# Who rounds the weights: ScalarE and VectorE with six slots in the feed-forward stages, and the conditioning summed on VectorE

### What is the reference?

```python
def modulate(x, g, shift, scale):
    return rms_norm(x, g) * (1.0 + scale[:, None, :]) + shift[:, None, :]

def add_branch(x, y, g, gate, weight):
    return x + weight * gate[:, None, :] * rms_norm(y, g)

def swiglu(h, w_gate, w_up, w_down):
    return (jax.nn.silu(h @ w_gate) * (h @ w_up)) @ w_down

def forward(x, c, w, past):
    for l in range(DEPTH):
        mod = (jax.nn.silu(c) @ w['ada_w'][l] + w['ada_b'][l]).reshape(B, 3, 3, D_MODEL)
        x = ffn_sublayer(x, w, mod, l, 0, 0)
        h = modulate(x, w['norm_pre'][l, 1], mod[:, 1, 0], mod[:, 1, 1])
        y, st = mixer_ab(h, w, ...) if l % 2 == 0 else mixer_gdn(h, w, ...)
        x = add_branch(x, y, w['norm_post'][l, 1], mod[:, 1, 2], 1.0)
        x = ffn_sublayer(x, w, mod, l, 2, 1)
```

### What does the change do?

The high part of a unit is made by ScalarE, by a Copy with fp32r output (`split_high`, L1134 of the kernel after). The low part is made by VectorE in the feed-forward stages (L1580) and by GpSimd in the mixer stages (L558). `w_hi` and `w_lo` have six slots in the feed-forward stages (four more lie at the end of the arena) and two in the mixers. `w_split` counts VectorE's units, `w_split_pool` GpSimd's. The conditioning reads `ada_w` transposed, one tile of 128 outputs by 1024 inputs at a time, and VectorE makes each output by one multiply and sum along the row against a broadcast row of `silu(c)`, twice for two tokens (L1592, into `mod` itself); the rows of `c` lie in the arena and are loaded and put through Silu twice, at the head and again behind the attention. The 128 tiles behind the head go 12, 10 and 10 to a block of ffn0, ffn1 and ffn2. The head makes 16 tiles where it made 24 (8 on VectorE, 8 on TensorE) and loads 512 KB for a tile; `x` is loaded first. The loops are written out, and the memset of `y` goes (the first block copies where it added).

```diff
+ADA_HEAD = 2 * KD
+ADA_RING = 4
+ADA_IN_BLOCK = (12, 10, 10, 0)
+RING, RING_MIXER = 6, 2
...
+    for n in range(UNITS):
+        name = stage_of(n)
+        ffn = name.startswith("ffn")
+        s = (n - 2 * FIRST[name]) % (RING if ffn else RING_MIXER)
+        slots.append(s)
+        before.append(held.get(s))
+        held[s] = n
+        rank.append(done[ffn])
+        done[ffn] += 1
...
+        w_hi = sb("w_hi", [P, RING_MIXER, D], F32R)
...
+        w_hi_more = nc.alloc_sbuf_tensor_at("w_hi_more", [P, RING - RING_MIXER, D], F32R, offset=ring_at)
+        w_lo_more = nc.alloc_sbuf_tensor_at("w_lo_more", [P, RING - RING_MIXER, D], F32R,
+                                            offset=ring_at + 4 * (RING - RING_MIXER) * D)
...
+            for n in range(0, UNITS, 2):
+                if n >= 4:
+                    wait_split(sp, n - 3)
+                sp.dma_start(raw[:, n // 2 % 2], io["w_stream"][n // 2]).then_inc(w_loaded[n // 2 % 2], 16)
...
-            def split_unit(s, u, n):
-                pool.tensor_tensor(w_hi[:, u], raw[:, s, u], one_col[:].broadcast_to([P, D]), ALU.mult)\
-                    .then_inc(w_rounded, 1)
+            def split_low(n):
                 pool.wait_ge(w_rounded, n + 1)
-                pool.tensor_tensor(w_lo[:, u], raw[:, s, u], w_hi[:, u].bitcast(F32), ALU.subtract)\
-                    .then_inc(w_split, 1)
+                pool.tensor_tensor(lo_of(n), raw[:, n // 2 % 2, n % 2], hi_of(n).bitcast(F32), ALU.subtract)\
+                    .then_inc(w_split_pool, 1)
...
-                add_branch(n)
+            split_lows("ab_in", 0, RING_MIXER)
+            add_branch(0)
+            split_lows("ab_in", RING_MIXER, 2 * AB_PAIRS)
+            split_lows("ab_out", 0, 2 * OUT_PAIRS)
+            add_branch(1)
+            add_branch(2)
+            split_lows("gdn_in", 0, RING_MIXER)
+            add_branch(3)
+            split_lows("gdn_in", RING_MIXER, 2 * GDN_PAIRS)
+            split_lows("gdn_out", 0, 2 * OUT_PAIRS)
+            add_branch(4)
+            add_branch(5)
...
-            def ada_total(c, parts, part):
-
-                pe.wait_ge(ada_used, 2 * KD * (c + 1))
-                products = [(t, g) for t in range(parts * ADA_HALF // P) for g in range(2)]
-                n = len(products) // 4
-                for t, g in products[part * n:(part + 1) * n]:
-                if part == 3:
-                    mm.then_inc(ada_turned, 1)
...
+            def product_step(n, k, hi, lo):
+                u = n % 2
+                for b in range(2):
+                    w = slice(k * P, (k + 1) * P)
+                    t = slice(b * HT, (b + 1) * HT)
+                    for i, (a, m) in enumerate(((hi_of, hi), (hi_of, lo), (lo_of, hi))):
+                        mm = pe.matmul(psum[:, 2 * u + b, 0:HT], a(n)[:, w], m[:, k, t],
+                                       start=(k == 0 and i == 0), stop=(k == KD - 1 and i == 2))
+                if k == KD - 1:
+                    mm.then_inc(unit_done, 1)
...
+            def unit(n, hi, lo, ready=None):
+
+                wait_split(pe, n)
+                pe.wait_ge(bank_free[n % 2], n // 2 + 1)
...
+            def ffn(f, name, n_pre):
+                for kb in range(KB):
+                    first = 2 * FIRST[name] + kb * 3 * KD
+                    if kb == 0:
+                        first_pair(first, h_hi, h_lo, lambda k: pe.wait_ge(h_ready, KD * n_pre + k + 1))
+                    for n in range(first + 2 * (kb == 0), first + 2 * KD):
+                        unit(n, h_hi, h_lo)
+                    for m in range(KD):
+                        unit(first + 2 * KD + m, hid_hi, hid_lo,
+                             None if m else lambda k: pe.wait_ge(hid_ready, KD * (KB * f + kb) + k + 1))
...
+        def ahead(n):
+            for m in (n + RING - 1, n + RING):
+                if m < UNITS and (in_ffn(m) or m - 2 * FIRST[stage_of(m)] < RING_MIXER):
+                    yield m
...
+            def split_high(n):
+                act.wait_ge(w_loaded[n // 2 % 2], 16 * (n // 4 + 1))
+                if HELD_BY[n] is not None:
+                    act.wait_ge(unit_done, HELD_BY[n] + 1)
+                act.activation(hi_of(n), raw[:, n // 2 % 2, n % 2], ACT.Copy).then_inc(w_rounded, 1)
+
+            def ada_load(t):
+
+                if t - ADA_RING >= ADA_HEAD:
+                    act.wait_ge(ada_used, ada_use(t - ADA_RING))
+                act.dma_start(ada_w[:, t % ADA_RING], io["ada_t"][t]).then_inc(ada_loaded[t % ADA_RING], 16)
+
...
+            def condition_rows(times):
+                act.dma_start(c_rows, bass.AP(io["c_rows"].tensor, 0, [[0, P], [D, 2], [1, D]])).then_inc(c_rows_loaded, 16)
+                act.wait_ge(c_rows_loaded, 16 * times)
+                act.activation(c_rows, c_rows, ACT.Silu).then_inc(c_rows_ready, 1)
...
+            def ffn(f, name):
+                for pair in range(FIRST[name], FIRST[name] + FFN_PAIRS - KD // 2):
+                    n, j = 2 * pair, (pair - FIRST[name]) % (FFN_PAIRS // KB)
+                    t = ada_tile.get(pair, ADA_TILES) + ADA_RING - 1
+
+                    if t < ADA_TILES and (f or t < ADA_HEAD + KB * ADA_IN_BLOCK[0]):
+                        ada_load(t)
+                    if j < KD:
+                        act.wait_ge(unit_done, n + 1)
                         act.activation(split(silu[:, j % 2]), halves(0), ACT.Silu).then_inc(bank_free[0], 1)
+                    for m in ahead(n):
+                        split_high(m)
...
+                act.dma_start(ada_second[k], io["ada_k"][k]).then_inc(ada_second_loaded[k], 16)
+                if k == 0:
+                    act.wait_ge(c_loaded, 16)
+                    act.activation(c_t[:], c_t[:], ACT.Silu).then_inc(c_ready, 1)
+                    condition_rows(1)
+                act.dma_start(ada_first[k], io["ada_t"][k]).then_inc(ada_first_loaded[k], 16)
+            act.wait_ge(x_loaded, 16)
+            squares(0, x)
             act.wait_ge(in_loaded, 16 * N_IN)
-            squares(0, x)
             rsqrt_mean(0)
+            for t in range(ADA_HEAD, ADA_HEAD + ADA_RING - 1):
+                ada_load(t)
+            for n in range(RING_MIXER):
+                split_high(n)
...
+            for n in range(RING_MIXER, RING - 1):
+                split_high(n)
+            ffn(0, "ffn0")
+            y_squares(1, lambda k: y_evacuated("ffn0", k))
...
+                split_high(2 * n0 + m + RING_MIXER)
...
+            def out_evacuated(name, k):
+
+                split_high(2 * FIRST[name] + k + RING_MIXER)
+                act.wait_ge(bank_free[k % 2], FIRST[name] + k // 2 + 2)
...
             rsqrt_mean(3)
+            for n in range(RING_MIXER, RING - 1):
+                split_high(2 * FIRST["ffn1"] + n)
+            condition_rows(2)
+            for t in range(ADA_HEAD + KB * ADA_IN_BLOCK[0], ADA_HEAD + KB * ADA_IN_BLOCK[0] + ADA_RING - 1):
+                ada_load(t)
...
                 act.activation(split(conv_in[:, m % 2, CW - 1:]), halves(b), ACT.Copy)
                 act.activation(conv_s[:, m, CW - 1:], psum[:, b + 1, HT - TS:HT], ACT.Copy)\
                     .then_inc(bank_free[m % 2], 1)
+                split_high(2 * n0 + m + 2 + RING_MIXER)
...
             rsqrt_mean(9)
+            act.wait_ge(state_stored, 16 * 9)
+            for n in range(RING_MIXER, RING - 1):
+                split_high(2 * FIRST["ffn3"] + n)
...
+            def ada_sums(t, w, used, before):
...
                 for g in range(2):
...
+                    dve.scalar_tensor_tensor(w if g else ada_junk, w, 1.0, c_rows[:, g], ALU.mult, ALU.mult,
+                                             accum_out=mod[:, t, g:g + 1]).then_inc(used, 1)
+
+            def ada_step(t):
+                dve.wait_ge(ada_loaded[t % ADA_RING], 16 * ((t - ADA_HEAD) // ADA_RING + 1))
+                ada_sums(t, ada_w[:, t % ADA_RING], ada_used, ada_use(t - 1))
...
+                    q, first = KD * (KB * f + kb), FIRST[name] + kb * (FFN_PAIRS // KB)
                     for j in range(KD):
...
+                        n = 2 * (first + j)
+                        low, later = (list(ahead(n)) + [None, None])[:2]
+                        if low is not None and in_ffn(low):
+                            split_low(low)
+                        if n // 2 in ada_tile:
+                            ada_step(ada_tile[n // 2])
...
-                        dve.wait_ge(bank_free[1], n + 2)
+                        if later is not None and in_ffn(later):
+                            split_low(later)
```

390 lines of the change are left out of this document (175 added, 215 removed).

### What did one profiled run look like?

The page is one execution under the profiler, slowest core; times in us unless marked ns, Lnnn a source line. Parts: engine busy times, 40 slices in busy tenths (PEclk is TensorE's granted clock), DMA queues, the critical chain, the costliest instruction groups (busy, mean ns, idle before and its releaser), DMA issues.

```text
span 3966.7 us, 63424 instructions
## 1 busy us (share of the span) xinstructions
PE 3697.3 (93%) x26506; PEld 3441.6 (87%) x26506; DVE 1991.0 (50%) x2200; ACT 580.2 (15%) x1157; POOL 2197.0 (55%) x956
## 2 busy tenths in 40 slices
PE   6999999899999899999899999989889997999997
PEld 3999999778567899999789999978878777999997
DVE  5734636549533737356553443566765335322334
ACT  2000000321332200000210000042132123000001
POOL 3767767556003567667666777756600005777775
PEclk9999999899789999999899999989999658999998
DMA  5333323243001324223122232212300001222221
GB/s 204 136 108 111 136 101 118 78 107 131 7 22 43 106 97 144 106 106 140 64 95 101 105 113 100 101 56 75 79 9 1 1 1 54 85 87 93 85 85 65
DMA packets 80752, 342.75 MB, mean 86 GB/s; under 512 B 13960, under 2 KB 17544, under 8 KB 50936
## 3 DMA queue, kind: packets, MB, share of 16 engines
q1 hardware_dynamic: 36976, 248.02, 17.6%
q10 hardware_dynamic: 43656, 93.04, 7.3%
HBM read 329.93 MB, written 11.11 MB: 86 GB/s over the span
## 4 chain that ended last, share of the span: by engine, by line
PE 74%; issue 12%; POOL 6%; DVE 5%; ACT 2%; ACTq 1%; POOLq 0%; DVEq 0%
PE psum L578 61%; POOL w_lo L494 3%; POOL w_hi L491 2%; PE psum L562 2%; DVE arena L1532 1%; PE psum L1001 1%; PE psum L983 1%; PE psum L943 1%; PE psum L955 1%; PE psum L1004 1%; PE psum L1002 1%; PE psum L958 1%; ACTq L1141 1%; PE psum L545 1%; PE psum L616 1%
## 5 line engine op out<-in xcount | busy, mean ns | idle before, releaser
L491 POOL TENSOR_TENSOR w_hi<-raw,one_col 128x1024 fp32r<-128x1024 f32 x464 | 934.7, 2014 | 1682.9 <-PE psum L600 829.4
L578 PE MATMUL psum<-h_hi,w_hi 128*128 128x272 f32 x5120 | 1489.5, 291 | 21.9 <-POOL w_lo L494 16.1
L578 PE MATMUL psum<-h_hi,w_lo 128*128 128x272 f32 x5120 | 1481.5, 289 | 0.0
L578 PE MATMUL psum<-h_lo,w_hi 128*128 128x272 f32 x5120 | 1477.8, 289 | 0.0
L494 POOL TENSOR_TENSOR w_lo<-raw,w_hi 128x1024 fp32r<-128x1024 f32 x464 | 1221.2, 2632 | 36.4
L578 PEld LDWEIGHTS psum<-h_hi,w_hi 128*128 128x128 f32 x5120 | 965.2, 189 | 43.1 <-issue 42.0
L578 PEld LDWEIGHTS psum<-h_lo,w_hi 128*128 128x128 f32 x5120 | 965.4, 189 | 0.2 <-issue 0.2
L578 PEld LDWEIGHTS psum<-h_hi,w_lo 128*128 128x128 f32 x5120 | 964.5, 188 | 0.0
L578 PE MATMUL psum<-hid_hi,w_hi 128*128 128x272 f32 x2048 | 607.4, 297 | 0.6
L578 PE MATMUL psum<-hid_hi,w_lo 128*128 128x272 f32 x2048 | 600.1, 293 | 0.0
L578 PE MATMUL psum<-hid_lo,w_hi 128*128 128x272 f32 x2048 | 598.0, 292 | 0.0
(11 more groups left out here) (284 smaller groups left out, 3328.3 us busy)
## 6 DMA issues: line engine op xcount, KB each, us to landing
raw<-in_w_stream SPq DMA_DIRECT2D x232, 1024.0 KB, 4.8
arena<-in_ada_w ACTq DMA_DIRECT2D x72, 768.0 KB, 5.6
arena<-in_ada_w ACTq DMA_DIRECT2D x32, 384.0 KB, 4.3
spare<-in_ada_w ACTq DMA_DIRECT2D x5, 768.0 KB, 16.9
rel_spread<-arena ACTq DMA_DIRECT2D x1, 3072.0 KB
spare_h<-in_ada_w ACTq DMA_DIRECT2D x3, 768.0 KB, 15.7
x<-in_x_t SPq DMA_DIRECT2D x1, 2176.0 KB, 18.6
out_y_t<-x SPq DMA_DIRECT2D x1, 2176.0 KB, 7.0
```

The source lines that it names most:

```text
L491: pool.tensor_tensor(w_hi[:, u], raw[:, s, u], one_col[:].broadcast_to([P, D]), ALU.mult)\
L578: mm = pe.matmul(psum[:, 2 * u + b, 0:HT], a[:, u, w], m[:, k, t], start=(k == 0 and i == 0), stop=(k == KD - 1 and i == 2))
```

### How fast was the old version?

| what | value |
|---|---|
| median of 3 runs (lowest to highest) | 3966.67 us (3966.28 to 3976.24) |
| profiled execution, first to last instruction | 3966.7 us |
| granted TensorE clock, mean over the span | 0.937 of full |
| busy share: PE, PEld, DVE, ACT, POOL | 93%, 87%, 50%, 15%, 55% |
| matmuls and as many weight loads | 26506 |
| DMA | 342.75 MB, 86 GB/s mean |

### Did it help?

Faster: a run takes 3.3% less time than it did.

The changed kernel takes 3837.2 us (median of 4 runs, 3836.57 to 3839.62) against 3966.48 before: a ratio of 0.9672, 95% interval 0.9658 to 0.9685. The forecast was 3832. The profiled execution has a span of 3835.8 us, so its trace can be laid beside that of before, stage by stage.

What follows compares the result with a forecast made beforehand. TensorE was taken as the bound, slowed by conditioning in ffn0 to ffn2. Terms -137.6 - 3 - 23 - 9 + 4.5 + 8 + 28 - 2.5 = -134.6 from 3966.7 gave 3832 us, range 3812 to 3852.

Steps and rivals of the forecast that it cites:

- What bounds the kernel: Whole kernel: TensorE bounds it; all four feed-forward stages should run at ffn3's pace, -137.6 us.
- The cause in the feed-forward stages: ffn0 to ffn2: conditioning costs the time, by TensorE's one-column sums and VectorE's steps beside GpSimd; 137.6 us together.
- So waits explain little: Feed-forward matmuls of L578: only 21.9 us of waits in the whole run, so TensorE's time per unit matters.
- The head: Before ffn0: normalising starts at 47 us instead of 70.59, +7 of it work behind the last tile; -23 us.
- Stage ends: Five stage ends: the sum of squares' last step gets faster with GpSimd idle, 1.9 us each; -9 us.
- Start of ffn1: Between ab_out and ffn1: roundings, c rows, Silu, Squares and table loads one after another on ScalarE; +4.5 us.
- ab_in: In ab_in: a rounding delays the Relu that releases TensorE's third score product, nine times 0.9; +8 us.
- gdn_in: In gdn_in: rounding and low part behind a wait, 3.5 us in seven turns, plus 3.5 for lower clock; +28 us.
- VectorE was no bound: Rival, feed-forward: VectorE becomes the bound with low parts of 5.3 us, deciding from 3.8; above 4200 us; chance 0.03.
- Written-out code: Rival, unrolled loops: code reaches TensorE too slowly, 0.05 to 0.35 us a unit; 3850 to 3966 us; chance 0.05.
- The mixers did wait: Against a rival that the mixers don't wait, so 8 + 28 us fall away: 3796 us; chance 0.12.
- the rival with longer waits: Mixers: lower clock after every gdn_in gap, slower lows, ScalarE's queue holding up ab_in; 3852 to 3890 us; chance 0.20.

Runs made afterwards that it cites:

- b_steps: Kernel before the change, VectorE's feed-forward conditioning steps after each block's first cut from 1536 or 768 columns to 64: 3879.7 us.
- head_sp: Changed kernel, SyncE instead of ScalarE issuing the head's ada_w loads, VectorE making two low parts before its wait for the turned rows: 3798.7 us.
- ab_late: Changed kernel, ScalarE's rounding in ab_in put behind a group's first Relu instead of ahead of it: 3829.2 us.
- gdn_early: Changed kernel, in gdn_in ScalarE rounds a pair's first unit ahead of the Square that waits for TensorE: 3795.2 us.

### Why was the prediction right, and where it was not?

- **What bounds the kernel: right.** The chain has TensorE alone in four stages of equal length. The forecast's -137.6 came out as -141.1 in the 94 units (62.4, 61.8, 16.0 and 0.9), its -3 between first and second pair as -4.0.
- **The cause in the feed-forward stages: right in what it named, loose in how.** Both parts of the old conditioning are shown to cost (40.1 and 25.0). "TensorE alone" holds for the chain of ffn3; in ffn0, from 92 to 724 us, 19% of it are GpSimd, VectorE and issue. "So waits explain little" was read from the row of L578 alone; TensorE's wait for VectorE stands in the row of L562, 35.0 us, and the matmuls behind it ran slower. hid_lo's 2800 ns, read as the mark of the steps beside GpSimd, is none: in ffn3 of before, which has no step and keeps the pace, it is the same (groups by line, 3369 to 3940 us):

```profile
L1608 DVE TENSOR_TENSOR hid_lo<-arena,hid_hi 128x544 fp32r<-128x544 f32 x32 | 89.5, 2798 | 1.1
```

  That the change needs GpSimd to be silent there was implied and is wrong: with its low parts back the stages keep their pace. Nor was GpSimd too slow by itself: with both parts and two slots it fed ffn3 before the change, and 720 matmuls in b_steps, at TensorE's pace. It fell behind in ffn0 and ffn1, beside steps of 1536 columns (waits of 5.6 and 5.5 us); in ffn2, beside steps of 768, and in ffn3 they are 0.8.
- **The head: the mis-sized term.** "Behind the last tile stand ... (+7)" was +12.8: normalising started at 52.15, not 47. The last tile of `ada_w` was there at 39.40, as the forecast's 40 had it. But TensorE's products, which I let run beside the landings, came after its sums and ended at 33.69 + 13.89 = 47.6. head_sp shows that ScalarE's queue set that time, and that without it the transfers end last, at the 40 us of the forecast, with TensorE's products beside them (40.5).
- **Stage ends: right**, -9.0 in four places against -7: the last step of the sum of squares (L1660 after) takes 0.72 us at each, where it took 2.65. No run leaves out that step alone.
- **Start of ffn1: +4.1 for +2.5.** ScalarE's timeline of the changed kernel, which answers to the earlier trace rows, has a wait that I had not counted:

```profile
1207.24 1.99 ACT L1134 ACTIVATE w_hi_more<-raw 128x1024 fp32r<-128x1024 f32 x2
1210.77 1.06 ACT L1134 ACTIVATE w_hi_more<-raw 128x1024 fp32r<-128x1024 f32 x1 [1.54 <-DMA raw<-in_w_stream]
...
1211.84 1.28 ACT L1145 ACT_TABLE_LOAD   x1
1215.11 1.91 ACT L1145 ACTIVATE arena<-arena 128x2048 f32<-128x2048 f32 x1 [1.98 <-DMA arena<-in_c_rows]
```

  The third rounding waits 1.54 us for a pair that can only be loaded once VectorE has made the first two low parts. Other parts of the sum missed both ways: the eight Squares took 9.7 us, not 5.3, since they wait for TensorE's sums, while the table load (1.28) lies inside the landing of the rows of c and costs nothing of its own. The table load begins where the rounding ends (1210.77 + 1.06 against 1211.84) and takes 1.28, and the one ahead of the next logarithm (1226.62 to 1227.90) is followed by it at 1227.92. So the miss isn't the drain that the Trainium skill ("ScalarE: Activation LUTs", What ACT_TABLE_LOAD costs) counts: this trace shows none, and the earlier trace rows showed none ahead of its load. By that page the term, +7.3 less one stage end, would have been +5.4.
- **ab_in: right**, +7.4 for +8, and by the mechanism named, as ab_late shows; the close number is in part luck. The wait for a Relu grew by 0.55 us in each of eight places, not by 0.9 in nine, and the stretch itself lies between +6 and +11 in traces that leave `ab_in` alone.
- **gdn_in: mechanism right, a term mis-sized.** The gap was +3.4 in each of seven turns, as worked out. The lower clock was put at 3.5 us for the stage, since the one slow pair of the earlier trace rows cost 1.14; it was 2.5 in each turn, 17 in all. Against that 8 us came back instead of 2.5. Net +33.3 for +25.5.
- **The rivals.** VectorE was no bound: a low part took 1.22 us, far from the 3.8 at which it decides. Written-out code cost nothing that shows, at 126.2 ns a matmul. The mixers did wait; of the rival with longer waits, the lower clock behind every gap came true, its other parts did not.

The terms that missed, head +4.5, gdn_in +7.8, ffn1 +1.6, and -4.4, -2, -0.6 and -3.2 in the feed-forward, at the stage ends, in ab_in and in the rest, nearly cancel: 3.7 us are left of a forecast 134.6. That the sum was nearer than its terms is luck.

### What carries over to other kernels?

A piece of work that is moved to an idle engine inherits every wait of that engine's queue: look at what stands ahead of it, and put it ahead of the wait if its own inputs are there (gdn_early won 38 us in its stage by moving one call). An engine that supplies another needs a time below the consumer's and a slot in hand; here three slots fed TensorE as well as six, and two did where no long step ran beside the supplier. Look for the wait at every line of the engine that bounds, not only at its busiest one: 35 us of TensorE's waits stood at the small sums. And a gap in front of TensorE may cost more than its length: matmuls behind gaps of 4 to 6 us ran at a lower granted clock and took about 2 us more for 96.
